# The tile stage of a hybrid SSD/MLA decoder step in another order, on one Trainium2 core

### Which function is being tuned?

```python
xn = rmsnorm(x)                                        # 1040 prompt rows and 8 sample rows, 1024 wide
z, xBC, dt, c_q, lat, k_rope = split(xn @ w_in)        # 512, 768, 8, 384, 256, 32 columns
q = rmsnorm(rope(rmsnorm(c_q) @ w_uq))                 # 8 heads of 96
k, v = split(rmsnorm(lat) @ w_ukv); k = rmsnorm(concat(k, rope(k_rope)))
xa = silu(causal_conv(xBC)); dt = softplus(dt + bias)  # conv of 4 taps
acs = cumsum(dt * A)                                   # within each chunk of 128
y = ssd_scan(xa, dt, acs)                              # exact chunked scan, state 64 per head
ys = rmsnorm((y + D * xs) * silu(z))
```

### Which lines change?

It touches only `tiles_block`, two semaphores for the stores of `ys`, and the wait on them in attention's block.

1. TensorE's loop: `turn_latents(t)`, `project_queries(t+1)`, `project_latents(t+1)`, `turn_heads(t-1)`, `turn_x(t+2)`, `up_queries(t)`, `up_latents(t)`.
2. VectorE's loop: `norm_latents(t+1)` and `low_rows(t+2)` ahead of `head_sums(t)`; ScalarE's: `square_latents(t+1)` and `high_rows(t+2)` ahead of `copy_queries(t)`; GpSimd's: `latent_rstd`, `rope_key` ahead of `rope_queries`, `head_rstd`.
3. `head_rstd` makes k's factors and q's in two powers of 8 columns, each with its own sums and semaphore.
4. The last three parts of w2 and the first half of the steps move into tile 7, the second half and the cumulated products into tile 8 (last in the loop, which now runs over all 9), between `project_z(0)` and `turn_heads(7)`; `silu_z(0)` and `copy_z(0)` move up. `acsT` and the products use other banks and buffers. SyncE stores and spreads the cumulated steps within tile 8.
5. `load_w2` stands ahead of `store_x` and `store_latents`, the eighth already at t = 4.
6. The first convolution works on all 6 column groups at once (12 VectorE operations and a copy).
7. `ys` has two buffers; VectorE carries the state of the last chunk ahead of its norm; the table load at ScalarE's end comes earlier.

```diff
@@ SyncE
         for t in range(NT + 1):
+            if t < KD - 1:
+                load_w2(t)
+            if t == 4:
+                load_w2(KD - 1)
             if t < LAST:
                 store_x(t + 1)
                 store_latents(t + 1)
-            if t < KD:
-                load_w2(t)
             if t == LAST:
...
+                sp.wait_ge(S["acsT_copied"], 1)
+                sp.dma_start(s["acs"].rearrange("t (h i) -> (t h) i", h=SH), acsT[:, :]).then_inc(acs_stored, 16)
+                sp.wait_ge(acs_stored, 16)
+                sp.wait_ge(S["kvu_ready"], LAST + 1)
+                spread_acs(0)
+                spread_acs(1)
+                sp.wait_ge(xT_stored, 32 * LAST)
+                load_turned(2)
             store_heads(t)
...
-            if t == LAST:
+            data("y_normed", t)
+            n = chunk(t - 1)
+            at = 0 if t == 1 else META + (t - 2) * P
+            sp.dma_start(s["ys"][at:at + n, :], ys[(t - 1) % 2][0:n, :]).then_inc(stored[("ys", "ys1")[(t - 1) % 2]], 16)
+            if t == LAST - 1:
                 sp.wait_ge(S["z_ready"], LAST + 1)
                 for n in ("qT", "kT", "v"):
                     sp.wait_ge(stored[n], 16 * (NT + 2))
                 for i in range(loads.EARLY):
                     loads.load(sp, i)
-            data("y_normed", t)
...
@@ GpSimd
-            out(rstd(stq[0:R, 2 * H:4 * H], stq[0:R, 0:2 * H]), "qk_rstd")
+            out(rstd(stq[0:R, 3 * H:4 * H], stq[0:R, H:2 * H]), "k_rstd")
+            pool.wait_ge(S["q_sums"], t + 1)
+            out(rstd(stq[0:R, 2 * H:3 * H], stq[0:R, 0:H]), "q_rstd")
@@ ScalarE
+            if t < LAST:
+                square_queries(t + 1)
+                square_latents(t + 1)
+            else:
+                cumulative()
+                copy_z(0)
             if t > 0:
                 copy_keys(t - 1)
...
@@ VectorE
+            if t < LAST:
+                take_steps(t + 1)
+                norm_latents(t + 1)
+            else:
+                steps_done()
+                decays()
             if t > 0:
                 keep_queries(t - 1)
+            if t + 2 <= LAST:
+                low_rows(t + 2)
+            if t == LAST - 1:
+                for kd in range(BEFORE, KD):
+                    low_w2(kd)
+                steps_from()
             head_sums(t)
             norm_heads(t)
-            norm_latents(t + 1)
-            if t + 2 <= LAST:
-                low_rows(t + 2)
...
@@ TensorE
             turn_latents(t)
             if t < LAST:
                 project_queries(t + 1)
+                project_latents(t + 1)
             else:
                 project_z(0)
+                pe.wait_ge(S["dt_done"], 1)
+                flat = dts[:, DTZ, :, :].rearrange("p t h -> p (t h)")
+                product(ps[:, 3, 0:n], [upper[:, :]], [flat], None)
+                product(ps[:, 3, n:2 * n], [ones[:, :]], [flat], "acs_ready")
             if t > 0:
                 turn_heads(t - 1)
-            up_queries(t)
-            up_latents(t)
-            if t < LAST:
-                project_latents(t + 1)
             if t + 2 <= LAST:
                 turn_x(t + 2)
+            up_queries(t)
+            if t == LAST:
+                pe.wait_ge(S["acs_taken"], 1)
+                pe.wait_ge(S["cll_done1"], LAST + 1)
+                turn([ps[0:n, 1, 3 * P:4 * P]], [dts[:, ACS, :, :].rearrange("p t h -> p (t h)")], "acsT_ready")
+            up_latents(t)
```

More of the change, by code:

```diff
@@ L494, in _ @@
         norm_x(0)
+        pool.memset(ones[:, :], 1.0)
         pool_steps(pool, pool.memset(upper[:, :], 1.0))
@@ L511, in _ @@
                 rope_key(t + 1)
-        pool.wait_ge(S["kv_ready"], LAST + 1)
-        out(pool.memset(raw[0][:, :, 0:3], 0.0), "halo_clear")
+            if t == LAST:
+                pool.wait_ge(S["kv_ready"], LAST + 1)
+                out(pool.memset(raw[0][:, :, 0:3], 0.0), "halo_clear")
+            rope_queries(t)
+            head_rstd(t)
         pool.wait_ge(S["kvu_ready"], LAST + 1)
-        pool.memset(ones[:, :], 1.0)
         pool.memset(state[:, :], 0.0)
@@ L545, in square_x @@
             after(act, "x_normed", t)
-            after(act, "qk_sums", t - 2)
+            after(act, "q_sums", t - 2)
             out(act.activation(junk[0:R, :], x[t % 2][0:R, :], ACT.Square, scale=D ** -0.5,
@@ L700, in _ @@
             copy(ukv_hi[:, n, :], ukv_raw[:, n, :], "ukv_hi")
-        for t in range(NT):
+        for t in range(NT + 1):
             if t > 0:
@@ new lines, in convolve_first @@
+        def convolve_first():
+            for j in range(2):
+                dve.wait_ge(S[f"qT_copied{j}"], LAST + 1)
+            dve.wait_ge(S["halo_clear"], 1)
+            dve.wait_ge(S["sconv_copied"], 1)
+            dve.wait_ge(S["raw_copied1"], 1)
+            states = sT[:, :, 0:CW0].rearrange("p c (b k) -> p c b k", k=3)
+            for kk in range(4):
+                tap = bc(conv_w[:, :, kk], META, 2), bc(conv_w[:, :, kk], NS, 2)
+                srcs = raw[0][:, :, kk:kk + META], raw[0][:, :, 3 + META:3 + ODD] if kk == 3 else states[:, :, :, kk]
+                for lo, hi, w, src in zip((0, META), (META, ODD), tap, srcs):
+                    dst = summed[:, :, lo:hi] if kk == 0 else ex[:, :, lo:hi]
+                    ins = dve.tensor_tensor(out=dst, in0=src, in1=w, op=ALU.mult)
+                dve_steps(dve, ins)
+                more = bc(conv_b, ODD, 2) if kk == 0 else ex[:, :, 0:ODD]
+                ins = dve.tensor_tensor(out=summed[:, :, 0:ODD], in0=summed[:, :, 0:ODD], in1=more, op=ALU.add)
@@ L873, in convolve @@
             out(ins, "conv_done")
-            if odd:
-                out(dve.tensor_copy(raw[0][:, :, P:P + 3], raw[0][:, :, META:META + 3]), "halo_done")
+            out(dve.tensor_copy(raw[0][:, :, P:P + 3], raw[0][:, :, META:META + 3]), "halo_done")
+        def convolve(t):
+            dve.wait_ge(S["tap_done"], t)
+            for kk in range(1, 4):
+                for j in range(CT):
+                    ins = dve.scalar_tensor_tensor(out=summed[:, j, :], in0=raw[t % 2][:, j, kk:kk + P],
+                                                   scalar=conv_w[:, j, kk:kk + 1], in1=summed[:, j, :],
+                                                   op0=ALU.mult, op1=ALU.add)
+                if kk < 3:
+                    dve_steps(dve, ins)
+            out(ins, "conv_done")
         def gate(dst, tanh, src):
@@ L914, in decays @@
             dve.wait_ge(S["acs_taken"], 1)
[L915 removed]
+            out(dve.tensor_tensor(out=flat(DIN, dtt), in0=ps[:, 3, n:2 * n], in1=flat(ACS), op=ALU.subtract), "din_done")
         def segments(t):
@@ L1337, in __init__ @@
         self.loaded = [sem(f"a_loaded{t}") for t in range(5)]
-        self.stored = {n: sem("t_stored_" + n) for n in "ys lat kr qT kT v".split()}
+        self.stored = {n: sem("t_stored_" + n) for n in "ys ys1 lat kr qT kT v".split()}
         self.last_stored = sem("t_last_stored")
```

168 lines of the change are left out of this document (61 added, 107 removed).

### Where does the old version spend its time?

How to read it: one execution, slowest core, us unless ns; L and a number is a source line. 1 busy time by engine, 2 the same in 40 slices (tenths; PEclk the granted TensorE clock), 3 DMA queues, 4 the chain that set the end, 5 groups by cost and what they waited for, 6 DMA issues and landing times. The chain is left out here.

```text
span 2075.9 us, 34717 instructions
## 1 busy us (share of the span) xinstructions
PE 1927.1 (93%) x13082; PEld 1622.6 (78%) x13082; DVE 1130.5 (54%) x1946; ACT 659.4 (32%) x1334; POOL 603.7 (29%) x548
## 2 busy tenths in 40 slices
PE   6777789948998999999999899999999999999998
PEld 4666568826667777777777688899989998899887
DVE  4343366735764766665667655554444444444444
ACT  5332334424443444444454522211111111111110
POOL 3333313220003532333333532522322232223211
PEclk9888999968998999999999999999999999999999
DMA  5444332283401104422223211220122012201202
GB/s 173 121 133 123 98 115 82 87 177 100 120 16 37 21 25 150 113 73 66 64 76 93 93 42 32 82 62 10 52 61 61 21 40 61 61 30 31 61 20 82
DMA packets 188285, 153.73 MB, mean 74 GB/s; under 512 B 62617, under 2 KB 166930, under 8 KB 188026
## 3 DMA queue, kind: packets, MB, share of 16 engines
q1 hardware_dynamic: 186970, 150.92, 25.2%
q0 software_dynamic: 144, 1.08, 0.2%
q10 hardware_dynamic: 1040, 0.00, 0.0%
HBM read 123.92 MB, written 28.07 MB: 73 GB/s over the span
## 5 line engine op out<-in xcount | busy, mean ns | idle before, releaser
L3012 PE MATMUL sm_ps<-nT_hi,f_gu_hi 128*128 128x344 f32 x1056 | 337.8, 320 | 1.7 <-DVE f_e L2971 1.4
L3012 PE MATMUL sm_ps<-nT_hi,f_gu_lo 128*128 128x344 f32 x1056 | 337.2, 319 | 0.0
L3012 PE MATMUL sm_ps<-nT_lo,f_gu_hi 128*128 128x344 f32 x1056 | 337.2, 319 | 0.0
L2198 POOL TENSOR_TENSOR s_b_latT<-s_b_latT_hi,s_b_latT_lo 128x1024 f32<-128x1024 f32 x64 | 153.8, 2403 | 326.3 <-DVE s_b_latT_lo L2270 326.3
L2297 DVE TENSOR_REDUCE s_b_ssq<-s_b_ksq 128x8 f32<-128x512 f32 x256 | 172.3, 683 | 115.3 <-ACT s_b_ksq L2142 113.3
L2142 ACT ACTIVATE s_b_ksq<-sm_ps 128x512 f32<-128x512 f32 x256 | 153.0, 598 | 204.1 <-PE sm_ps L2390 166.8
L2390 PE MATMUL sm_ps<-s_b_wk_hi,s_b_latT_hi 128*128 128x512 f32 x512 | 207.1, 404 | 5.2 <-ACT s_b_ksq L2142 5.2
L3012 PEld LDWEIGHTS sm_ps<-nT_hi,f_gu_hi 128*128 128x128 f32 x1056 | 198.7, 188 | 3.0 <-DVE f_e L2971 1.7
L2390 PE MATMUL sm_ps<-s_b_wk_hi,s_b_latT_lo 128*128 128x512 f32 x512 | 200.5, 392 | 0.0
L2390 PE MATMUL sm_ps<-s_b_wk_lo,s_b_latT_hi 128*128 128x512 f32 x512 | 199.9, 390 | 0.0
L3012 PEld LDWEIGHTS sm_ps<-nT_hi,f_gu_lo 128*128 128x128 f32 x1056 | 198.5, 188 | 0.0
(11 more groups left out here) (404 smaller groups left out, 3779.5 us busy)
## 6 DMA issues: line engine op xcount, KB each, us to landing
p_latn<-in_cache_kv_latent SPq DMA_DIRECT2D x256, 128.0 KB, 2.0
gu_raw<-in_w_gate SPq DMA_DIRECT2D x22, 512.0 KB, 4.5
gu_raw<-in_w_up SPq DMA_DIRECT2D x22, 512.0 KB, 5.6
f_wd_raw<-in_w_down SPq DMA_DIRECT2D x11, 1024.0 KB, 4.8
t_w_raw<-in_w_in SPq DMA_DIRECT2D x8, 640.0 KB, 4.4
t_seg<-s_acs SPq DMA_DIRECT2D x9, 512.0 KB, 5.0
t_x<-in_x_prompt SPq DMA_DIRECT2D x8, 512.0 KB, 5.9
s_xh<-t_xh SPq DMA_DIRECT2D x8, 512.0 KB, 5.8
```

Of the source, the lines that this page charges most:

```text
L2198: out(pool.tensor_tensor(out=flat(latT), in0=flat(latT_hi).bitcast(F32), in1=flat(latT_lo).bitcast(F32), op=ALU.add), "sum_done")
L3012: ins = pe.matmul(ps[:, bank + j, 0:W], w[fi][:, j, k, :], x[:, k, cols], start=(k == 0 and w is gu_hi and x is nT_hi), stop=(k == KD - 1 ...
```

### How long did it take before?

| | us |
|---|---|
| median of 3 runs | 2075.2 |
| the profiled execution, its own time | 2077.66 |
| its span in the trace | 2075.9 |
| tile stage, from the first turned latents to those of tile 8 | 23.8 to 225.4 |
| last tile and cumulated steps | 225.4 to 269.2 |
| scan | 269.2 to about 447 |
| hand-over to attention, first attention product | 469.1 |
| TensorE busy, whole span | 1927.1 (93%) |
| mean granted clock, whole span | 0.965 |

### What was predicted before the run?

Stages run one behind the other, bounded by TensorE's waits in tiles and last tile and by the hand-over; 67.1 + 9.2 + 2.2 (first scan projection) + 5.4 = 83.9 us off 2075.2 gives 1991 us, range 1984 to 2005.

### What happened to the run time?

The kernel now needs 4.1% less time.

The changed kernel takes 1990.18 us (median of 4 runs, 1986.42 to 1991.62), the kernel before 2074.7 beside it: 0.9589 of it, 95% interval 0.9572 to 0.9605. The forecast was 1991 in 1984 to 2005. The profiled execution took 1989.34 us, its span is 1987.6; the forecast for it was 1993.8. That span is 88.3 less than the profiled span of before; of it 83.2 had been gained when attention's first product started. The other 5.1 lie in stages whose instructions no edit touches.

The account below looks back on a forecast made before the run.

Parts of the forecast that it names:

- Part 1: Tile stage: with the new order no TensorE wait is left, 134.5 us against 201.6, 67.1 less.
- E: Time mark in the tile stage: the end of a tile's k/v up-projection, from which the next tile's steps are counted.
- Part 2: Last tile and steps: 34.6 us against 43.8, 9.2 less, with two new stalls and 1.7 charged for slow matmuls.
- The stall for the steps: Last tile, before the cumulated product: TensorE waits 3.0 us for VectorE's steps, done at F+9.2.
- F: Time mark in the last tile: the start of its turned latents.
- The stall for the keys: Last tile, before the q up-projection: TensorE waits 2.3 us for ScalarE's copy of the turned keys.
- Part 3: Hand-over to attention: two ys buffers and the earlier state end SyncE's wait, 5.4 us less; 36 us of issue stay.
- The rule on VectorE and GpSimd: VectorE with two SBUF inputs and GpSimd reading SBUF exclude each other; steps 0.4 later, sum 83.5 instead of 83.9.
- The head chain: Rival, tile stage: an 8-column power costing 2.91 delays q; some 1.1 us per tile, 2001 us; chance 0.16.
- The clock: Rival, tiles and first scan projection: slow stretches stay without the gaps, 13 us less gained, 2004 us; chance 0.05.
- The hand-over: Rival, hand-over to attention: it doesn't move, SyncE's order being the same; 5.4 us less gained, 1997 us; chance 0.08.
- Transfers: Rival, tile stage: transfers at 120 GB/s at most make a tile 28.5 us, 2085 us in all; chance 0.02.

Follow-up runs that it names:

- e2: The changed kernel with VectorE's latents and low rows of the next tiles behind the scaled heads again: 2075.28 us, 1.001 of before.
- e3: The changed kernel with TensorE's old loop order for tiles 0 to 7, VectorE's and ScalarE's latents behind the turned heads' copies: 2035.61 us, 0.9813 of before.
- e6: The changed kernel with VectorE's steps between tile 7's sums, turned keys copied ahead of z, taps' loads issued earlier: 1982.18 us, 0.9551 of before.
- e10: The changed kernel with only VectorE's steps moved between tile 7's two sums: 1987.07 us, 0.958 of before.
- e7: The changed kernel with the first convolution as in before, 48 narrow operations: 1994.79 us, 0.9615 of before.
- e4: The changed kernel with one buffer for ys and VectorE's last norm ahead of its last carry: 1997.82 us, 0.9632 of before.
- e5: The changed kernel with 15 of attention's 27 loads issued ahead of the last stores, the other 12 at attention's start: 1982.07 us, 0.9545 of before.
- e8: The kernel of e6 with the last of three low parts of w2 behind tile 7's sum for k: 1984.2 us, 0.9561 of before.
- e1: The changed kernel with both head factors in one power of 16 columns again, waiting for both sums: 1994.64 us, 0.9622 of before.

### Why was the prediction right, point by point?

**Part 1** (67.1 less; measured 201.6 - 132.2 = 69.4). The claim that everything keeps up held to a tenth: in the tile from E = 106.95 k is scaled at E+4.9 (said: 5.0), q at E+6.75 (6.8), VectorE ends at E+14.05 (13.8), and TensorE wants it at E+16.6. The power over 8 columns took 1.65 (1.6):

```profile
111.06 1.65 POOL L408 TENSOR_TENSOR t_stq<-t_stq,t_mhalf 128x8 f32<-128x8 f32 x1
...
111.44 0.41 DVE L860 TENSOR_TENSOR t_k<-t_kr,t_stq 128x256 f32<-128x256 f32 x1
...
112.74 0.96 DVE L863 TENSOR_TENSOR t_q<-t_q,t_stq 128x768 f32<-128x768 f32 x1 [0.88 <-POOL t_stq L408]
...
112.94 1.18 POOL L408 TENSOR_TENSOR t_stx<-t_stx,t_mhalf 128x1 f32<-128x1 f32 x1
```

The mis-sized terms are the turns: at 0.12 each they made 3.5 us, measured from the first of a part to the next part they are 0.47 + 1.75 + 0.79 = 3.0. So a full tile is 16.6 and not 17.0, which makes 2.0 us in the five of them. Tile 1 took 15.8, since the heads it turns are those of tile 0, 24 rows wide: the step "6 x 17.0" treated it as full, another 1.2. Tile 0 took 17.5, not 16.5, its slow start being longer than the 1.4 charged. By the same sum the slow stretch behind before's gap of 6.8 was 25.2 - 6.8 - 16.6 = 1.8 and not 1.4 in the tile that was read. e2 and e3 show that the gain takes both engines' orders.

**Part 2** (9.2 less in the last tile; measured 43.8 - 37.4 = 6.4). These terms were wrong by 2.8 us net, and part 1's error hid it. Up to the end of the up-projections the prediction had charged too much: 20.5 + 1.7 = 22.2 us where it took 21.0. The stall for the steps was said to be 3.0, it was 3.8: steps done at F+10.0, not F+9.2. The stall for the keys was said to be 2.3 and was 0.6, since the heads in front of it were turned at half speed: the slow stretch and the stall share one span of time, and both had been charged. Behind the up-projections it had charged too little. The taps were said to land at F+20.3, in time; TensorE waited 2.82 for them, until F+23.8. The prediction had seen the order of SyncE's list and mis-sized what stands in it: SyncE waited for tile 7's keys until 170.65 (F+14.6), the reload of x took 2.33 us to issue (0.54 in before), and the last tap was issued at F+19.3:

```profile
170.65 0.33 SPq L298 DMA_DIRECT2D s_kT<-t_kT  x1
...
171.65 2.33 SPq L284 DMA_DIRECT2D t_xh<-s_xh  x1
...
174.51 0.41 SPq L327 DMA_DIRECT2D t_sconv<-in_state_conv  x1
```

The wait in turn slowed the first matmuls of x/B/C: that projection took 9.9 us, not 8.4 (8.4 in e6). e6 removes all three waits and gets 9.7 us back, 7.2 of waits and 2.5 of slow matmuls; e10 shows that with the first alone 3.8 come out. The first scan projection took 8.49 (said 8.4; 2.1 less).

The first convolution was said to cost nothing beside the first scan projection; that held for the wide form, whose gate is done at 198.5 where TensorE wants it at 201.9. It was no reason to count the edit as nothing. With the narrow form (e7) the chain from that projection's start is 1.4 for the copied q, 7.8 for the convolution and 0.7 for tanh and gate, 9.9 us where the projection covers 8.6: TensorE waits 1.27 for it and 1.1 more behind it, and 1.6 are left at attention. The prediction named the cover and did not add up what lies under it.

In before the convolution did not lie beside this projection but ahead of it, and the prediction took the 9.1 us wait for the cumulated steps without asking what held them up. The trace of before shows it: their product was done near 260, but ScalarE took it only behind the tanh of that same convolution, for which it waited on VectorE:

```profile
259.66 0.39 PE L1048 MATMUL t_ps<-t_dts,t_ones 128*128 128x72 f32 x2
...
268.43 0.29 ACT L658 ACTIVATE t_ex<-t_ps 128x144 f32<-128x144 f32 x1 [9.11 <-DVE t_ps L869]
...
269.14 0.43 PE L1066 MATMUL t_ps<-t_ident,t_dts 128*72 128x128 f32 x1 [9.09 <-ACT t_dts L746]
```

So what ended the 9.1 us is that the steps no longer stand behind the convolution; that moving them alone would have done it was not tried.

**Part 3** (5.4 less; measured 5.3, and 5.4 in e4). SyncE goes through its last stores in 3.1 us (3.0). The 36 us of issue stayed (36.3) and alone set this end, as said: e5 issues fewer loads ahead of the stores and takes 10 us off.

**Sum.** 69.4 + 6.4 + 2.1 + 5.3 = 83.2, and 83.9 were forecast. That the two agree to 0.7 is luck in part: part 1 gave 2.3 more than forecast, part 2 2.8 less. The mechanisms of parts 1 and 3 held; of part 2 the stalls were foreseen, their sizes and the taps' not.

**The rule on VectorE and GpSimd.** The trace agrees with the Trainium skill, page "SBUF — State Buffer", section "Who interferes with whom", where VectorE is first: e8 moves the delay with VectorE's instruction, and in a full tile GpSimd's power over 1 column takes 1.18 us, started inside VectorE's scaling of q, where one beside an idle VectorE took 0.56 (e2). The prediction applied it to a pair where it did not show: by it q's power of 1.65 could hold up VectorE's scaling of k's rotary part. That ran inside the power (111.44, in the lines above) and took 0.41, as long as in the two places of e1 where GpSimd did nothing beside it (0.41 or 0.42). What the rule did cost was the rotation of q behind three low parts in tile 7, some 2.1 us of GpSimd's time. That q came 1.0 later than said (F+8.3, said F+7.3) fits this: without it the addition for k's factor, at 159.22, could start behind k's sum, at 158.1. It is argued from the trace, no run shows it; the 0.4 that the prediction put beside the rule was 0.8 in the steps.

**The rivals.** The head chain does not set the tile: q is scaled 2.1 us before its turn, and even with 2.91 (e1) a full tile loses 0.26. The clock came back: 1.00 in full tiles. The hand-over moved. Transfers went at 204 to 249 GB/s in full tiles, well above the 126 below which they would have decided.

### What carries over to other kernels?

Where an engine's list holds work for two chains, put first what the bottleneck's next step needs, even if it is small: with TensorE's new order, two calls of VectorE in or out of their place were 83 us. An order is changed on all engines together: one engine's alone gave 31 us or cost 15. Before an edit is counted as hidden, add up what lies under the cover, and ask of each wait what stood ahead of it in the releaser's list; and a load whose data come just in time must be traced through the queue that issues it, with everything that stands ahead. After a change, look at who is idle next: SyncE's list and three orders in one tile held another 19 us.
